# Attention with probabilities normalised first and results computed already turned, and a new order of the slabs, the transposes and VectorE's work around it

## The chip, the cores and the metric

The kernel runs on one core of a Trainium2 chip. The metric is device time in microseconds (us) of one execution. Before the change it is 1362.32 us, the median of three runs from 1361.89 to 1362.42. Columns of the timelines below are start, duration, engine, line of the kernel, operation, what it writes <- what it reads, shapes and count; in brackets stands the engine's idle time before it and what ended it. PE is TensorE (PEld its weight loads), DVE VectorE, ACT ScalarE, SP SyncE.

## The reference

Two transformer blocks of 256 tokens and 1024 columns in float32. The first has a mixer (pooling and a "forgetting" attention of 8 heads of 64) and an MLP; the second starts with a SwiGLU, then a mixer with attention of 8 heads of 128 over selected keys, and further layers that the change doesn't touch. Both attentions have this core (cut):

```python
s = einsum('bhqd,bhkd->bhqk', qb, k) * scale + bias     # bias: c_t - c_s, or a table and a selection
s = where(kpos <= qpos, s, NEG_INF)
p = softmax(s, axis=-1)
o = einsum('bhqk,bhkd->bhqd', p, v)                     # then (pool_out, o) @ w_out, or o @ a_w_out
```

## The kernel before

All weights pass through the core once, as 228 slabs of 128x2048. SyncE loads a slab into one of three raw buffers; ScalarE writes its high part (`hi`, L539), VectorE subtracts that from the slab for the low part (`lo`, L820); TensorE multiplies high x high, high x low and low x high (L1386 to L1388). `lo_done` counts the low parts: TensorE may use slab m when it stands at m + 1, and SyncE may load into the raw buffer of slab m when the low part three slabs before is done. Each engine runs its instructions in the order in which they are written; for the slabs that is set by calls of `splits.upto(m)`, which do all slabs below m that aren't done yet.

The attentions, att1 and att2, run over four groups: g = 0, 1 are tile 0 of 128 queries (heads 0 to 3 and 4 to 7, 128 keys), g = 2, 3 are tile 1 (256 keys). For a group TensorE does `scores(g)` into two banks of `acc`; VectorE adds bias and mask and takes the maxima (`maxima(g)`); ScalarE does the exponentials into `hid` (`exps(g)`, L668; groups 2 and 3 use the same place, so `exps(3)` waits until `turn_probs(2)` is done); TensorE transposes the probabilities (`turn_probs(g)`, L1830), ScalarE copies them to `ptf` (`turned(g)`, L681); TensorE multiplies them by the values (`values(g)`, L1845), and VectorE scales the result by the reciprocal of the exponentials' sum into `att` (`scaled(g)`, L1071 and L1076). TensorE turns `att` of a tile with the identity (`turn_att(t)`, L1859), and ScalarE and VectorE write high and low part into `xt` (L546, L837). The output product takes four slabs: `out_slab(out, t, j)` is slab j for tile t, 12 products of 512 columns; for t = 0 it waits for the slab's low part. For tile 1 `out_part` does the halves apart. att1's slabs are w_out (first at `end` = w_in.end), att2's are a_out (`end` = a_in.end); the two slabs behind these belong to the next stage. In `between` and `filler` other work is put in: the pool mixer in att1, the two tiles of V (`v_tile0`, `v_tile1`) in att2. Behind the output product VectorE adds it to `h` (L843 in att1, L881 in att2), and TensorE turns the sums for the next norm (`turn_group`, L1480).

## Time and profile before

| what | value |
|---|---|
| median of three runs | 1362.32 us |
| the profiled execution: time, span | 1361.84 us, 1359.9 us |
| TensorE busy | 1351.5 us, 99% of the span |
| VectorE busy | 939.2 us, 69% |
| ScalarE busy | 674.7 us, 50% |
| low parts of the slabs, L820 | 228, 519.9 us |
| high parts of the slabs, L539 | 228, 433.8 us |
| transposes of results, L1859 | 24, 3.3 us |
| share of the DMA engines, slabs | 48.4% |

The share of busy time says which engine sets the pace over the whole; what happens inside the two attentions (some 45 to 90 us and 541 to 590 us from the span's start) has to be read from the timelines of the engines, one against the other.

### The profile page before, as it was taken

How to read it: one execution, taken by the hardware profiler on the slowest of the kernel's cores; microseconds unless marked ns; L12 is line 12 of the kernel's file. 1: busy time of each engine (PE TensorE's matmuls, PEld its weight loads, DVE VectorE, ACT ScalarE, POOL GpSimd, SP SyncE). 2: the span in 40 equal slices, each digit the busy share in tenths (PEclk: the TensorE clock that was granted, in tenths of full speed). 3: DMA queues.
4: the chain of work that ended last, by engine and by line, in shares of the span. 5: the costliest groups of instructions: out<-in, count | busy, mean ns of one | idle time of the engine just before them, and what ended most of it. 6: DMA issues, size and time to landing. Idle time of an engine off the chain costs nothing. (4 is left out here: it accounts for less than half of the span.)

```text
span 1359.9 us, 18452 instructions
## 1 busy us (share of the span) xinstructions
PE 1351.5 (99%) x7481; PEld 1173.6 (86%) x7481; DVE 939.2 (69%) x1106; ACT 674.7 (50%) x842; POOL 49.7 (4%) x77
## 2 busy tenths in 40 slices
PE   9999999999999999999999999999999999999998
PEld 8888888898888899888888888888888888888886
DVE  7777556776666778866666766666768877676665
ACT  6525434364444542654444554445554444554443
POOL 1010000020000100020000000000000000000000
PEclk9999999999999999999999999999999999999999
DMA  8638464545555473346454454455473555465540
GB/s 317 252 134 308 152 242 155 217 147 225 189 197 195 147 263 125 124 171 248 186 186 186 155 217 186 186 188 215 161 272 120 218 205 200 155 229 199 192 155 31
DMA packets 38483, 260.07 MB, mean 191 GB/s; under 512 B 4449, under 2 KB 4625, under 8 KB 8705
## 3 DMA queue, kind: packets, MB, share of 16 engines
q1 hardware_dynamic: 34848, 244.50, 48.4%
q0 software_dynamic: 3552, 14.40, 3.0%
q8 instruction: 61, 1.00, 0.3%
q14 instruction: 22, 0.17, 0.0%
HBM read 257.81 MB, written 2.64 MB: 192 GB/s over the span
## 5 line engine op out<-in xcount | busy, mean ns | idle before, releaser
L820 DVE TENSOR_TENSOR wlo<-raw,whi 128x2048 fp32r<-128x2048 f32 x228 | 519.9, 2288 | 72.7 <-ACT whi L539 72.5
L539 ACT ACTIVATE whi<-raw 128x2048 fp32r<-128x2048 f32 x228 | 433.8, 1909 | 34.6 <-DMA raw<-slabs_dram 26.7
L1386 PE MATMUL acc<-whi,ht 128*128 128x512 f32 x544 | 214.2, 394 | 0.0
L1387 PE MATMUL acc<-wlo,ht 128*128 128x512 f32 x544 | 212.4, 390 | 0.0
L1388 PE MATMUL acc<-whi,ht 128*128 128x512 f32 x544 | 211.9, 389 | 0.0
L1615 PE MATMUL mm<-xt,whi 128*128 128x512 f32 x848 | 201.5, 390 | 0.0
L1615 PE MATMUL tp<-xt,whi 128*128 128x512 f32 x848 | 201.4, 390 | 0.0
L1615 PEld LDWEIGHTS tp<-xt,whi 128*128 128x128 f32 x848 | 158.5, 188 | 33.2 <-DVE hid L935 0.6
L1615 PEld LDWEIGHTS mm<-xt,whi 128*128 128x128 f32 x848 | 158.7, 188 | 33.0 <-DVE hid L935 0.3
L935 DVE TENSOR_TENSOR hid<-mm,hid 128x512 f32<-128x512 f32 x58 | 40.1, 691 | 190.9 <-ACT hid L602 190.9
L602 ACT ACTIVATE hid<-mm 128x512 f32<-128x512 f32 x58 | 34.6, 597 | 265.3 <-PE mm L1622 255.6
L612 ACT ACTIVATE ht<-hid 128x256 fp32r<-128x256 f32 (+1 forms) x116 | 54.4, 469 | 176.8 <-DVE hid L1004 121.4
L1388 PEld LDWEIGHTS acc<-whi,ht 128*128 128x128 f32 x544 | 102.1, 188 | 21.7
L1386 PEld LDWEIGHTS acc<-whi,ht 128*128 128x128 f32 x544 | 102.4, 188 | 19.3
L1387 PEld LDWEIGHTS acc<-wlo,ht 128*128 128x128 f32 x544 | 102.4, 188 | 18.6
L1622 PEld LDWEIGHTS mm<-xt,wlo 128*128 128x128 f32 x848 | 108.7, 191 | 4.1
L1622 PE MATMUL tp<-xt,wlo 128*128 128x256 f32 x848 | 110.3, 283 | 0.0
L1622 PE MATMUL mm<-xt,wlo 128*128 128x256 f32 x848 | 110.0, 283 | 0.0
L1622 PEld LDWEIGHTS tp<-xt,wlo 128*128 128x128 f32 x848 | 106.2, 192 | 0.9
L954 DVE TENSOR_TENSOR ht<-hid,ht 128x256 fp32r<-128x256 f32 (+1 forms) x116 | 56.8, 490 | 35.4 <-ACT ht L612 35.4
L559 ACT ACTIVATE xt<-acc,st 128x128 fp32r<-128x128 f32 x96 | 27.4, 368 | 61.6 <-PE acc L1480 61.6
L1386 PE MATMUL mm<-whi,xt 128*128 128x512 f32 x146 | 57.8, 396 | 0.0
(249 smaller groups left out, 1602.5 us busy)
## 6 DMA issues: line engine op xcount, KB each, us to landing
raw<-slabs_dram SPq DMA_DIRECT2D x228, 1024.0 KB, 4.9
vec<-vectors_dram POOLq DMA_DIRECT2D x12, 512.0 KB, 5.4
raw<-first_dram SPq DMA_DIRECT2D x8, 384.0 KB, 5.6
tables_dram<-table_dram POOLq DMA_DIRECT2D x1, 1536.0 KB, 9.3
hlf<-slabs_dram SPq DMA_DIRECT2D x1, 1024.0 KB, 7.8
vec<-forget_dram POOLq DMA_DIRECT2D x1, 1024.0 KB, 9.3
h<-x_dram POOLq DMA_DIRECT2D x2, 512.0 KB, 6.1
htf<-tables_dram POOLq DMA_DIRECT2D x1, 1024.0 KB, 8.8
```

What stands on the lines that cost most here:

```text
L539: nc.scalar.activation(whi[:, m % RING, :], raw[:, m % RAW, :], ACT.Copy).then_inc(hi_done, 1)
L559: ins = nc.scalar.activation(to[:, k, :], src[:, k, :], ACT.Copy, scale=st[:, at:at + 1])
L602: nc.scalar.activation(halves_of(unit_buf(c, i)), pair[:, :, SEQ:N], ACT.Copy)\
L612: nc.scalar.activation(to, src, ACT.Copy).then_inc(stg.hi_ready, 1)
L820: nc.vector.tensor_tensor(wlo[:, m % RING, :], raw[:, m % RAW, :], whi[:, m % RING, :], ALU.subtract).then_inc(lo_done, 1)
L935: nc.vector.tensor_tensor(halves_of(unit_buf(c, i)), pair[:, :, 0:SEQ], halves_of(unit_buf(c, i)), ALU.add).then_inc(stg.evac, 1)
L954: nc.vector.tensor_tensor(to, x, hi, ALU.subtract).then_inc(stg.ht_ready, 1)
L1386: nc.tensor.matmul(out, a[0], b[0], start=first, stop=False)
L1387: nc.tensor.matmul(out, a[0], b[1], start=False, stop=False)
L1388: return nc.tensor.matmul(out, a[1], b[0], start=False, stop=last)
L1615: nc.tensor.matmul(halves_of(bank(i, b)), col(f.up[c] + k // 4, k % 4, at_of(i, b), P)[0], xt[:, :, k, :], start=k == 0, stop=False)
L1622: ins = nc.tensor.matmul(bank(i, b)[:, 0:SEQ], col(f.up[c] + k // 4, k % 4, at_of(i, b), P)[1], xt[:, 0, k, :], start=False, stop=k == KD - 1)
```

## The change

The probabilities are divided by their sum before they are transposed (`normalized(g)`, in place in `hid`, 128x512 or 128x1024), so `turn_probs` now waits for VectorE (`norm_ready`). `values(g)` swaps its operands: the values are the weights, the transposed probabilities the moving side, so the result comes out turned, one tile of 128 columns for each head of att2 and for each pair of heads of att1 (in the lower and the upper 64 partitions). `turn_att`, `scaled` and the buffer `att` go away; ScalarE and VectorE write `xt` straight from the values' bank, by group (`to_xt(g)`). The order changes on all three engines:

```diff
+                def to_xt(g):
+                    src, k, n = turned_values(a, g)
+                    t = GROUPS[g][0]
+                    act.wait_ge(a.pv_ready, g + 1)
+                    nc.scalar.activation(xt[:, 0, k:k + n, t * P:(t + 1) * P], src.rearrange("p (i n) -> p i n", i=n),
+                                         ACT.Copy).then_inc(a.hi_ready, 1)
...
@@ -696,25 +698,30 @@
                     splits.upto(end + RING - 1)
                     between()
                     exps(3)
+                    to_xt(0)
+                    to_xt(1)
                     turned(2)
-                    to_xt(0)
+                    to_xt(2)
+                    turned(3)
                     splits.upto(end + RING)
-                    turned(3)
-                    to_xt(1)
+                    to_xt(3)
                     return
                 splits.upto(end + 1)
                 exps(0)
                 exps(1)
                 turned(0)
                 turned(1)
-                splits.upto(end + 4)
+                splits.upto(end + 2)
                 to_xt(0)
+                to_xt(1)
                 exps(2)
+                splits.upto(end + 3)
                 turned(2)
                 exps(3)
+                to_xt(2)
                 turned(3)
-                splits.upto(end + RING - 1)
-                to_xt(1)
+                splits.upto(end + 4)
+                to_xt(3)
                 splits.upto(end + RING)
 
...
+                def normalized(g):
+
+                    dve.wait_ge(a.p_ready, g + 1)
+                    r, keys = RS + 4 * g, P * (GROUPS[g][0] + 1)
                     step(nc.vector.reciprocal(st[:, REC:REC + 4], st[:, r:r + 4]))
...
+                    p = by_head(hid[:, place_of(g):place_of(g) + 4 * keys])
+                    nc.vector.tensor_tensor(p, p, spread(st[:, REC:REC + 4], [[1, 4], [0, keys]]), ALU.mult)\
+                      .then_inc(a.norm_ready, 1)
+                    dve.wait_ge(a.norm_ready, g + 1)
+
...
                 if a is att1:
                     maxima(0)
                     maxima(1)
                     evacuate(w_in, len(IN_UNITS) - 2, IN_UNITS[-2])
+                    normalized(0)
+                    normalized(1)
                     splits.upto(end + 2)
                     maxima(2)
                     between()
+                    normalized(2)
                     maxima(3)
-                    scaled(0)
-                    scaled(1)
+                    to_xt(0)
+                    to_xt(1)
+                    normalized(3)
                     splits.upto(end + 4)
-                    turned(0)
-                    scaled(2)
+                    to_xt(2)
                     splits.upto(end + RING - 1)
-                    scaled(3)
+                    filler()
+                    to_xt(3)
                     splits.upto(end + RING)
-                    filler()
-                    turned(1)
                     return
                 maxima(0)
                 maxima(1)
+                normalized(0)
+                normalized(1)
+                between()
                 splits.upto(end + 1)
-                between()
-                scaled(0)
-                scaled(1)
+                to_xt(0)
                 maxima(2)
-                turned(0)
+                to_xt(1)
+                normalized(2)
                 maxima(3)
                 filler()
+                splits.upto(end + 2)
+                normalized(3)
+                splits.upto(end + 3)
+                to_xt(2)
                 splits.upto(end + 4)
-                scaled(2)
-                scaled(3)
-                turned(1)
+                to_xt(3)
                 splits.upto(end + RING)
...
                 def turn_probs(g):
                     t, hh = GROUPS[g]
-                    pe.wait_ge(a.p_ready, g + 1)
+                    pe.wait_ge(a.norm_ready, g + 1)
...
                     v_ready(g)
                     if g >= 2:
 
...
+                        pe.wait_ge(a.xt_ready, g - 1)
+                    for pair in range(2):
+                        for i in (2 * pair, 2 * pair + 1):
+                            for kb in range(t + 1):
+                                p = place_of(g) + kb * N + i * P
+                                if a is att1:
+                                    out = mm[i % 2 * DH1:(i % 2 + 1) * DH1, g % 2, pair * P:(pair + 1) * P]
+                                else:
+                                    out = mm[:, g % 2, i * P:(i + 1) * P]
+                                ins = nc.tensor.matmul(out, value(kb, 4 * hh + i), ptf[:, p:p + P],
+                                                       start=kb == 0, stop=kb == t)
                     ins.then_inc(a.pv_ready, 1)
...
                     pool_unit(1, 1)
                     scores(3)
                     between()
-                    turn_probs(2)
                     pe.wait_ge(pool.xt_ready, 2)
+                    pe.wait_ge(a.p_ready, 3)
                     out_slab(out, 0, 0)
                     pe.wait_ge(pool.xt_ready, 4)
                     values(0)
                     values(1)
+                    turn_probs(2)
                     out_slab(out, 0, 1)
-                    turn_att(0)
                     values(2)
                     turn_probs(3)
+                    pe.wait_ge(a.xt_ready, 1)
                     out_slab(out, 0, 2)
                     values(3)
+                    pe.wait_ge(a.xt_ready, 2)
                     out_slab(out, 0, 3)
                     out_slab(out, 1, 0)
-                    turn_att(1)
                     out_slab(out, 1, 1)
-                    pe.wait_ge(a.xt_ready, 2)
+                    pe.wait_ge(a.xt_ready, 4)
...
                 values(0)
                 values(1)
                 scores(3)
-                filler(lambda: turn_att(0))
-
+                filler()
+
+                pe.wait_ge(a.xt_ready, 1)
+                pe.wait_ge(a.p_ready, 3)
+                out_slab(out, 0, 0)
+                out_slab(out, 0, 1)
                 turn_probs(2)
-
-                pe.wait_ge(a.xt_ready, tiles // 4)
-                out_slab(out, 0, 0)
+                pe.wait_ge(a.xt_ready, 2)
+                out_slab(out, 0, 2)
                 values(2)
                 turn_probs(3)
-                out_slab(out, 0, 1)
+                out_slab(out, 0, 3)
                 values(3)
-                out_slab(out, 0, 2)
-                turn_att(1)
-                out_slab(out, 0, 3)
-
-                pe.wait_ge(a.xt_ready, tiles // 4 + 1)
+
+                pe.wait_ge(a.xt_ready, 3)
                 out_part(out, 1, 0, 0)
                 out_part(out, 1, 1, 0)
-                pe.wait_ge(a.xt_ready, tiles // 2)
+                pe.wait_ge(a.xt_ready, 4)
                 out_part(out, 1, 2, 0)
                 turn_group(following, 0)
...
+            def v_tile1():
+
+                pe.wait_ge(att2.xt_ready, 1)
                 pe.wait_ge(a_in.evac, LAST_A - 1)
                 u = A_UNITS[LAST_A]
-                token_part(LAST_A % 2, u.m, u.i, range(4), release=True)
-                turn()
-                token_part(LAST_A % 2, u.m, u.i, range(4, KD), release=True)
+                token_part(LAST_A % 2, u.m, u.i, range(KD), release=True)
```

Left out are signatures, the removed `turn_att` and `tp_to_xt`, and `turned_values(a, g)`, which gives the bank of the values and the place in `xt`.

VectorE in att2, before, from the maxima of group 3 on: L1058 and L1065 end `maxima(3)`, L1140 evacuates the second tile of V, L820 are the low parts, L1071 and L1076 scale, L837 writes the low part of `xt`, L881 adds the output product to `h`.

```order
L1315 SCALAR_TENSOR_TENSOR acc<-acc,htf 128x1024 [waits att2_sc_ready]
L1317 TENSOR_TENSOR acc<-acc,reg 128x1024 [waits vector_step]
L1058 TENSOR_REDUCE st<-acc 128x4 [waits att2_p_ready,vector_step]
L1065 TENSOR_SCALAR st<-st 128x4 [waits vector_step]
L1140 TENSOR_SCALAR reg<-mm,st 128x512 [waits slab_used]
L820 TENSOR_TENSOR wlo<-raw,whi 128x2048 [waits hi_done] x3
L1071 RECIPROCAL st<-st 128x4 [waits att2_pv_ready]
L1076 TENSOR_TENSOR hlf<-mm,st 128x512 [waits att2_xtp_ready,vector_step]
...
L837 TENSOR_TENSOR xt<-tp,xt 128x4x128 [waits att2_hi_ready,att2_att_ready]
...
L820 TENSOR_TENSOR wlo<-raw,whi 128x2048 [waits hi_done] x2
L881 SCALAR_TENSOR_TENSOR h<-acc,h 128x512 [waits a_out_acc_ready] x2
```

The same piece after the change; L1059 and L1066 end `maxima(3)`, L1072 and L1074 are `normalized(3)`, L827 are the low parts of the slabs, L1082 is `to_xt`, L882 the sum.

```order
L1059 TENSOR_REDUCE st<-acc 128x4 [waits att2_p_ready,vector_step]
L1066 TENSOR_SCALAR st<-st 128x4 [waits vector_step]
L1146 TENSOR_SCALAR reg<-mm,st 128x512 [waits slab_used]
L827 TENSOR_TENSOR wlo<-raw,whi 128x2048 [waits hi_done]
L1072 RECIPROCAL st<-st 128x4 [waits att2_p_ready]
L1074 TENSOR_TENSOR hid<-hid,st 128x1024 [waits vector_step]
L827 TENSOR_TENSOR wlo<-raw,whi 128x2048 [waits hi_done,att2_norm_ready]
L1082 TENSOR_TENSOR xt<-mm,xt 128x4x128 [waits att2_hi_ready]
L827 TENSOR_TENSOR wlo<-raw,whi 128x2048 [waits hi_done]
L1082 TENSOR_TENSOR xt<-mm,xt 128x4x128 [waits att2_hi_ready]
L827 TENSOR_TENSOR wlo<-raw,whi 128x2048 [waits hi_done] x2
L882 SCALAR_TENSOR_TENSOR h<-acc,h 128x512 [waits a_out_acc_ready] x2
```

The low parts of the second to the fourth slab of a_out stood together behind L1140; now the second stands there, the third behind `normalized(3)`, the fourth behind `to_xt(2)`, and the next stage's two behind `to_xt(3)`.

TensorE in att2, before, from `turn_probs(2)` on, the first row of each piece: L1830 are transposes of the probabilities, L1386 the first product of an output slab, L1845 the values, L1859 the transposes of the results.

```order
L1830 MATMUL tp<-idf,hid 128x128 [waits att2_xt_ready,att2_pt_ready,att2_p_ready]
...
L1386 MATMUL acc<-whi,xt 128x512 [waits lo_done,att2_xt_ready]
...
L1845 MATMUL mm<-reg,hlf 128x128 [waits att2_att_ready,a_in_evac,att2_pt_ready]
...
L1830 MATMUL tp<-idf,hid 128x128 [waits att2_pt_ready,att2_p_ready]
...
L1386 MATMUL acc<-whi,xt 128x512 [waits lo_done]
...
L1845 MATMUL mm<-reg,hlf 128x128 [waits att2_att_ready,a_in_evac,att2_pt_ready]
...
L1386 MATMUL acc<-whi,xt 128x512 [waits lo_done]
...
L1859 MATMUL tp<-idf,hlf 128x128 [waits att2_xt_ready,att2_att_ready]
```

And after (L1831, L1392, L1851):

```order
L1392 MATMUL acc<-whi,xt 128x512 [waits lo_done,att2_p_ready,att2_xt_ready]
...
L1392 MATMUL acc<-whi,xt 128x512 [waits lo_done]
...
L1831 MATMUL tp<-idf,hid 128x128 [waits att2_pt_ready,att2_norm_ready]
...
L1831 MATMUL tp<-idf,hid 128x128 [waits att2_pt_ready]
...
L1392 MATMUL acc<-whi,xt 128x512 [waits lo_done,att2_xt_ready]
...
L1851 MATMUL mm<-hlf,reg 128x128 [waits att2_xt_ready,a_in_evac,att2_pt_ready]
...
L1831 MATMUL tp<-idf,hid 128x128 [waits att2_pt_ready,att2_norm_ready]
...
L1392 MATMUL acc<-whi,xt 128x512 [waits lo_done]
```

The first two output slabs of tile 0 went ahead of the transposes of group 2, the third ahead of the values of group 2; the transposes of results are gone.

## Rows read from the trace of the kernel before

**Rows 1.** The page: busy time and share of TensorE; loads of slabs, us to landing.

```profile
PE 1351.5 (99%) x7481; PEld 1173.6 (86%) x7481; DVE 939.2 (69%) x1106; ACT 674.7 (50%) x842; POOL 49.7 (4%) x77
...
raw<-slabs_dram SPq DMA_DIRECT2D x228, 1024.0 KB, 4.9
```

**Rows 2.** Timeline of TensorE in attention 2.

```profile
548.46 1.03 PE L1830 MATMUL tp<-idf,hid 128*128 128x128 f32 x8
549.33 1.89 PE L2105 MATMUL acc<-reg 128*128 128x256 f32 x8
551.06 1.95 PE L1845 MATMUL mm<-reg,hlf 128*128 128x128 f32 x16
552.84 1.89 PE L2105 MATMUL acc<-reg 128*128 128x256 f32 x8
...
561.76 0.48 PE L1386 MATMUL acc<-whi,xt 128*128 128x512 f32 x1
...
564.62 1.95 PE L1845 MATMUL mm<-reg,hlf 128*128 128x128 f32 x16
...
582.26 0.62 PE L1480 MATMUL acc<-idf,h 128*128 128x128 f32 x4
```

**Rows 3.** Timeline of VectorE in attention 2.

```profile
546.65 0.17 DVE L1065 TENSOR_SCALAR st<-st 128x4 f32<-128x4 f32 x1
...
552.15 0.18 DVE L1071 RECIPROCAL st<-st 128x4 f32<-128x4 f32 x1 [2.48 <-PE mm L1845]
552.36 0.69 DVE L1076 TENSOR_TENSOR hlf<-mm,st 128x512 f32<-128x512 f32 x1
...
554.05 1.23 DVE L1315 SCALAR_TENSOR_TENSOR acc<-acc,htf 128x1024 f32<-128x1024 f32 x1
...
557.84 0.17 DVE L1065 TENSOR_SCALAR st<-st 128x4 f32<-128x4 f32 x1
...
563.64 0.74 DVE L1140 TENSOR_SCALAR reg<-mm,st 128x512 f32<-128x512 f32 x1
564.30 6.68 DVE L820 TENSOR_TENSOR wlo<-raw,whi 128x2048 fp32r<-128x2048 f32 x3
...
581.48 1.28 DVE L881 SCALAR_TENSOR_TENSOR h<-acc,h 128x512 f32<-128x512 f32 x2
```

**Rows 4.** Timeline of ScalarE in attention 2.

```profile
548.15 0.21 ACT L668 ACTIVATION_READ_ACCUMULATOR hid<-acc,st 128x1 f32 x1
...
558.92 0.48 ACT L668 ACTIVATE hid<-acc,st 128x256 f32<-128x256 f32 x1
...
560.62 0.23 ACT L668 ACTIVATION_READ_ACCUMULATOR hid<-acc,st 128x1 f32 x1
561.66 1.09 ACT L681 ACTIVATE hlf<-tp 128x512 f32<-128x512 f32 x2 [0.81 <-PE tp L1830]
...
571.42 1.92 ACT L539 ACTIVATE whi<-raw 128x2048 fp32r<-128x2048 f32 x1 [3.23 <-DMA raw<-slabs_dram]
```

**Rows 5.** Timeline of TensorE in attention 1.

```profile
45.16 1.26 PE L2031 MATMUL acc<-reg 64*128 64x128 f32 x16
...
62.73 1.04 PE L1830 MATMUL tp<-idf,hid 128*128 128x128 f32 x8
...
66.57 1.89 PE L1845 MATMUL mm<-reg,hlf 128*128 128x64 f32 x16
```

**Rows 6.** Timeline of ScalarE in attention 1.

```profile
67.50 0.47 ACT L668 ACTIVATE hid<-acc,st 128x256 f32<-128x256 f32 x1 [3.73 <-DVE st L1063]
...
69.31 1.09 ACT L681 ACTIVATE hlf<-tp 128x512 f32<-128x512 f32 x2
```

**Rows 7.** Windows: us; busy PE, PEld, DVE, ACT, POOL; granted clock; DMA; GB/s.

```profile
1353.00:1354.00 1.00, 0.70 (x4) 0.23 (x2) 0.20 (x1) 0.88 (x3) 0.00 (x0) 1.00 0.47 176
...
1357.00:1358.00 1.00, 0.00 (x0) 0.00 (x0) 0.00 (x0) 0.07 (x1) 0.00 (x0) 0.52 0.37 135
```

**Rows 8.** One line's instructions: ns min/median/max, first and last start in us.

```profile
L1941 PE MATMUL acc<-wlo x8: 628/628/792, 1.5 to 4.7; 128*128 128x512 f32 x8
```

More of the change, by code:

```diff
@@ L290, in build @@
         GROUPS = [(t, hh) for t in range(TT) for hh in range(2)]
-        ptf, att = hlf[:, 0, :], hlf[:, 1, :]
+        ptf = hlf[:, 0, :]
         gate_raw = reg[:, U1:U1 + KD * GATE_W]
@@ L315, in place_of, with turned_values @@
             return N * g if GROUPS[g][0] == 0 else 0
+        def turned_values(a, g):
+            hh = GROUPS[g][1]
+            tiles = 2 if a is att1 else 4
+            return mm[:, g % 2, 0:tiles * P], (4 if a is att1 else 0) + hh * tiles, tiles
         def key_blocks(g):
@@ L541, in _ @@
             splits = Splits(hi, SLABS)
-            def tp_to_xt(ready, g, k, t, done):
-                act.wait_ge(ready, g + 1)
-                nc.scalar.activation(xt[:, 0, k:k + 4, t * P:(t + 1) * P], by_head(tp[:, g % 2, :]),
-                                     ACT.Copy).then_inc(done, 1)
             def xt_hi(n, g):
@@ L654, in gelu_gate, with attention @@
                 ins.then_inc(mixb.gate_ready, 1)
-            def attention(a, tiles, base, end, between=None):
+            def attention(a, end, between=None):
                 def exps(g):
@@ L682, in turned @@
                                              tp[:, n % 2, :], ACT.Copy).then_inc(a.pt_ready, 1)
-                def to_xt(t):
-                    for j in range(tiles // 4):
-                        tp_to_xt(a.xtp_ready, tiles // 4 * t + j, base + 4 * j, t, a.hi_ready)
+                def to_xt(g):
[4 more added lines that the diff above has]
+                                         ACT.Copy).then_inc(a.hi_ready, 1)
                 if a is att1:
@@ L749, in pooled @@
                                          scale=st[:, PSC + g:PSC + g + 1]).then_inc(pool.hi_ready, 1)
-            attention(att1, WIDTH // P, WIDTH // P, w_in.end, pooled)
+            attention(att1, w_in.end, pooled)
             norm(n0, squares=False)
@@ L772, in _ @@
                     relus(INDEX_AFTER[n])
-            attention(att2, D // P, 0, a_in.end)
+            attention(att2, a_in.end)
             norm(n3)
@@ L1044, in normalize_v, with attention @@
                   .then_inc(vln.done, 1)
-            def attention(a, width, tiles, base, end, post, between, filler):
+            def attention(a, end, post, between, filler):
                 def maxima(g):
@@ L1244, in first_sums @@
                 layer_stats(l0, 0)
-            attention(att1, DH1, WIDTH // P, WIDTH // P, w_in.end, forget_and_mask, pooled, first_sums)
+            attention(att1, w_in.end, forget_and_mask, pooled, first_sums)
             layer_rest(l0, n0, 0, 0)
@@ L1317, in bias_and_select @@
                 step(nc.vector.tensor_tensor(s, s, spread(sel, [[0, 4], [1, keys]]), ALU.add))
-            attention(att2, DH2, D // P, 0, a_in.end, bias_and_select,
+            attention(att2, a_in.end, bias_and_select,
                       lambda: evacuate(a_in, LAST_A - 1, A_UNITS[LAST_A - 1]),
@@ L1799, in fused, with attention @@
                     tail_by_tile()
-            def attention(a, score, value, width, out, between, filler, following, v_ready):
-                tiles = HEADS * width // P
+            def attention(a, score, value, out, between, filler, following, v_ready):
                 def scores(g):
@@ L1824, in turn_probs @@
                             pe.wait_ge(a.pt_ready, n - 1)
-                        if g == (3 if a is att1 else 2) and kb < tiles // 4:
-                            pe.wait_ge(a.xt_ready, kb + 1)
                         for i in range(4):
@@ L2125, in _ @@
                                                          V2 + kb * D + (head + 1) * DH2],
-                      DH2, a_out, v_tile0, v_tile1, n3, v_ready)
+                      a_out, v_tile0, v_tile1, n3, v_ready)
             fused(ffb, f_ffb, n3, n4)
```

50 lines of the change are left out of this document (9 added, 41 removed).

## Prediction

> **What bounds the kernel now.** I read the page first: TensorE is busy for 1351.5 of 1359.9 us [rows 1], so whatever lengthens or shortens TensorE's own sequence moves the end, and a wait that is put into it is paid in full. Then I read the two attention stretches as timelines, engine by engine. In attention 2 TensorE goes from the first transposes of the probabilities (`turn_probs(0)` and `(1)`, 548.46) to the first transposes of the next norm (L1480, 582.26) without a gap that the rows show [rows 2]. The engine with no room there is VectorE: scaling, `maxima`, evacuation and three low-part subtractions (L820) stand one behind the other from 552.15 to 571 [rows 3]. These subtractions are what TensorE needs: `out_slab(0, j)` waits for the low part of weight slab j of a_out. I call those slabs a0 to a3, and the first two of the next stage b0 and b1. Before, the low parts of a1 to a3 come in one piece of 6.68 us from 564.30, ahead of everything that hangs on tile 1 [rows 3]. The change takes this piece apart.
>
> **Attention 2: where the new order leaves TensorE waiting.** I follow the chain on the clock of the profile before; attention 1 only shifts it.
>
> Up to `maxima(2)` little changes. `maxima(1)` ends at 546.82 [rows 3]; the exponentials of group 1 end at 548.36 [rows 4]. Normalising a 128x512 group costs a reciprocal and a product, 0.18 and 0.69 us by the scaling's rows, about 0.9 with the step between them [rows 3], so group 1 is normalised at 549.3. TensorE's second half of the first transposes, which could have gone on at 548.9, waits some 0.5 us for it. Then 0.66 for the evacuation (563.64 to 564.30) and 2.28 for the low part of a0 (6.68 for three, with small overlaps) bring VectorE to 552.3 [rows 3]. TensorE meanwhile does `scores(2)` (1.73) and the first half of `values` (0.9 of 1.78) and is there at 552.6 [rows 2]; ScalarE's copy of 128x512 (0.6, by L681's pair of that size, 1.09 with their overlap [rows 4]) and VectorE's subtraction (0.69) end at 554.1. So `maxima(2)` starts at 554.1, where it starts today, 554.05 [rows 3].
>
> From there on every step waits for the one before it:
> - `maxima(2)` takes 3.96 (554.05 to 558.01) [rows 3], `exps(2)` 1.93 (558.92 to 560.85) [rows 4]: 560.0. `normalized(2)` works on 128x1024, so 0.21 + 1.23, the 1.23 taken from L1315's row of that size [rows 3]: 561.5. `maxima(3)` 3.96 and the evacuation 0.66: 566.1. Only now the low part of a1, 2.28: **568.3**. TensorE, at 552.6 half through the first `values`, still has their other half (0.9), `scores(3)` (1.7, as `scores(2)`), the 24 products of V's tile 1 and the 12 of `out_slab(0,0)` (2.86 for 12 by the next point): it is there at 563.8 and waits **4.5 us** for a1.
> - `out_slab(0,1)` takes 2.86 (561.76 to 564.62) and `turn_probs(2)` 0.87 (548.46 to 549.33) [rows 2]: 572.1. `out_slab(0,2)` needs the low part of a2, and that now stands on VectorE behind `normalized(3)`, which needs `exps(3)`, which may overwrite the probabilities only after `turn_probs(2)`. So: the second copy of `turned(2)` 0.6 (L681's pair again), `exps(3)` 1.93 [rows 4], `normalized(3)` 1.44, low part of a2 2.28: **578.6**. TensorE waits **6.5 us**.
> - `out_slab(0,2)` 2.86 and `values(2)` 1.78 end at 583.25, `turn_probs(3)` at 584.1. `out_slab(0,3)` needs a3. ScalarE's high part of a3 is now behind `turned(3)`, so: both copies of `turned(3)` to 585.2, high part 1.92 (L539's row) [rows 4], low part 2.28: **589.4**. A wait of **5.2 us**.
> - `out_slab(0,3)` 2.86 and `values(3)` 1.78: 594.0. `to_xt(3)` on ScalarE 0.6, its high part of b0 1.92, then VectorE's low parts of b0 and b1 (4.5) stand ahead of the sum L881 (0.69, its pair 1.28 [rows 3]): 601.9. Half of tile 1's products, 4.3, cover part; TensorE waits **3.7 us** more before L1480.
>
> L1480 starts at 582.26 today [rows 2] and at 601.9 then: **+19.6 us**. The 16 transposes of results that leave (about 1.7 at 0.87 for eight [rows 2]) are in this figure, since TensorE's gain only makes it wait longer. The loads are not in it: SyncE asks for a slab when the low part three before it is done, so for a3 at 552.3, b0 at 568.3 and b1 at 578.6, and with 4.9 us to landing [rows 1] each lies there long before ScalarE reads it (585, 594.7, 596.7). Bounds: each of some twenty handovers may take 0.1 more, +2; copies shorter than their stand-ins, -1.5.
>
> **The clock.** The only long stretch in this trace in which TensorE does nothing is at the end: it is last busy between 1353 and 1354, and between 1357 and 1358 the granted clock is at 0.52, so mostly at its lower level of 1.2 GHz [rows 7]. Waits of 4.5, 6.5 and 5.2 us are longer than this, so I expect a fall after each; the 3.7 may go either way. What a fall costs: at the kernel's start eight products of 512 columns start 0.457 us apart (1.5 to 4.7), though the column of the granted clock reads 1.00 there, against 0.238 in a slab (2.86 for 12) [rows 2, 8]; 8 x 0.22 is 1.75 us, and it lies on the chain, since the slab product and the transposes or values behind a wait are what the next wait hangs on. Three falls: **+5.2**, from 0 (none) to 7.0 (four), and more if the clock stays low longer than it did at the start.
> The Trainium skill ("TensorE: Matmul & The Clock Gate", HAM oscillation) says that waits between bursts of products drop the clock to half, and that the burst behind the wait pays. The rows at the end of the program agree; by this rule all four waits would cost, 7.0 in place of 5.2.
>
> **Attention 1.** Here the low parts stay well ahead of TensorE, and the terms are small. Eight transposes of results leave: -0.9. `turn_probs(2)` (1.04 busy [rows 5]) fills today a wait for the pool's values and is moved behind `values(1)`, onto the path: +0.9. The values' products keep their number (48, by 2 passes) but have 64 columns of weights in place of 128, alternating between the halves of the array's columns. No row shows that shape. The nearest is `scores(0)` and `(1)`, which alternate between halves of its rows with 128 moving columns too: 16 in 1.26 against 16 of today's values in 1.89 [rows 5]; three groups, -1.9. Bounds: no overlap, 0 and then some for the switches; the full half, -2.8. New wait: `exps(3)` starts 1.44 later than 67.50 [rows 6], behind `normalized(2)`, and two copies (at most 1.1) stand ahead of `turned(2)`, which ends today at 70.40; so 72.9, where TensorE is at `values(2)` at about 71.5: +1.4. Sum **-0.5**, from -1.4 to +1.1.
> The Trainium skill ("TensorEngine Tiling", Performance Considerations and Key Properties) promises up to twice the pace for exactly this swap with two column tiles, but says that a change of mode drains the engine. The row of scores stands between the two; by the page's full factor the sum here would be -1.4.
>
> **Sum.** 19.6 + 5.2 - 0.5 = 24.3 us. Against the profiled execution's 1361.84 (span 1359.9 and 1.9 around it) that is 1386.1; the median of the runs shown, 1362.32, is 0.5 above this execution, so **1386.6 us**.
>
> **Rivals.**
> - *The waits come, the clock stays up*: 1362.3 + 19.1 = 1381.4. For it: no wait of 4 to 7 us between products is in this trace, only the end. Against: the clock there fell in less than 5 us.
> - *The clock stays low through the stretches between the waits* (about 4.5 us of work each, doubled, four times): up to +16 in place of 5.2, so 1390 to 1397. Against: at the start eight products were enough.
> - *Part of the waits only*: the wait for a1 is paid and the steps behind it overlap more than I see, 1362.3 + 4.5 + 1.75 - 0.5 = 1368, with each further wait that comes 5 us more, up to 1380. Against: each handover is a semaphore in the code with one thing in front of it.
> - *Not slower*: VectorE keeps up, TensorE never waits, and what remains is TensorE's own saving: 24 transposes (-2.6), values (-1.9), `turn_probs(2)` (+0.9), 1358.7. This decides at 563.8: if the low part of a1 is there by then, and a2's and a3's without tile 1. I find a1 4.5 us late, and still some 3 us late were the normalising free; so this needs an order other than the one built.
>
> **How the numbers follow.** Forecast, waits with two to four falls (1383 to 1391): 0.58. Waits without falls (1380 to 1383): 0.17. Clock low for longer (over 1391): 0.10. Part of the waits: 0.10. Not slower: 0.05. The range from 1380 to 1392 holds the first two and the lower edge of the third, about 0.8. A measurement here can tell 0.2%, 2.7 us, from no change: faster 0.03, same 0.02, slower 0.95.
>
> **What would show it.** In the profile after: TensorE idle four times in attention 2, three times until VectorE's low part (L827 there) with about 4.5, 6.5 and 5 us, then until the sum (L882 there) with about 4; the granted clock below 1 in the slices behind; `maxima(2)` at its old time less attention 1's gain; values of attention 1 in 1.2 to 1.3 per 16. Wrong would be: no idle before `out_slab(0,2)`; waits of ScalarE for slabs that haven't landed; or attention 1 moved by more than 1.5 either way.

## The result and the profile after

The changed kernel takes 1388.86 us (median of 5 runs, 1388.43 to 1389.38) against 1361.89 before (5 runs, 1361.57 to 1362.42). It is slower by 27.0 us; the ratio is 1.0197, 95% interval 1.0186 to 1.0207. The prediction of 1386.6, with a range from 1380 to 1392, held; it started from 1362.32, the median of three runs, 0.4 above that of the five. The profiled executions have spans of 1386.5 and 1359.9 us.

The page of the kernel after shows at once that the time is not spent on more work. This is TensorE's line of part 1, then TensorE and its granted clock in the 40 slices of part 2 (34.7 us each):

```profile
PE 1356.4 (98%) x7457; PEld 1174.3 (85%) x7457; DVE 942.5 (68%) x1108; ACT 675.3 (49%) x844; POOL 52.3 (4%) x77
...
PE   9999999999999999679999999999999999999998
...
PEclk9999999999999999799999999999999999999999
```

TensorE has 24 instructions fewer than in [rows 1], its transposes of results, and is still busy for 4.9 us longer. In the two slices from 554.6 to 623.9 us, which hold the end of attention 2, its busy share falls to 6 and 7 tenths, and in the first of them the granted clock to 7 tenths; its other slices are 9 and, at the end, 8, as they are before.

The timeline of TensorE after, attention 2 (start, us, engine, line, operation, in brackets the idle time ahead and what ended it):

```profile
548.87 0.66 PE L1831 MATMUL tp<-idf,hid 128*128 128x128 f32 x4 [0.37 <-DVE hid L1074]
...
567.72 0.79 PE L1392 MATMUL acc<-whi,xt 128*128 128x512 f32 x1 [4.76 <-DVE wlo L827]
...
580.44 0.76 PE L1392 MATMUL acc<-whi,xt 128*128 128x512 f32 x1 [6.51 <-DVE wlo L827]
...
593.78 0.79 PE L1392 MATMUL acc<-whi,xt 128*128 128x512 f32 x1 [4.92 <-DVE wlo L827]
...
607.54 1.11 PE L1486 MATMUL acc<-idf,h 128*128 128x128 f32 x4 [3.53 <-DVE h L882]
...
610.69 0.60 PE L1486 MATMUL acc<-idf,h 128*128 128x128 f32 x4
```

Before, the stretch had no gap [rows 2]. Now there are four large ones, ahead of slabs 1, 2 and 3 of the output product, each ended by VectorE's low part of that slab, and one ahead of the next norm's transposes, ended by the sum. L1480 of before (582.26) is L1486 here: 607.54. The second of these groups of transposes comes at 610.69; before it is this row of the same view:

```profile
584.11 0.60 PE L1480 MATMUL acc<-idf,h 128*128 128x128 f32 x4
```

That is 26.6 later, the difference of the spans: behind it nothing more is lost or given back.

The second part of the loss is the speed of what stands behind each wait. Windows of the kernel after, one for the burst behind each of the four (columns as in [rows 7]):

```profile
567.72:572.89 5.17, 5.17 (x13) 4.01 (x13) 0.00 (x0) 0.00 (x0) 0.00 (x0) 0.51 0.58 203
...
580.44:585.69 5.25, 5.25 (x12) 4.09 (x13) 0.00 (x0) 0.00 (x0) 0.00 (x0) 0.50 0.54 200
...
593.78:597.97 4.19, 4.19 (x13) 3.34 (x14) 0.00 (x0) 0.00 (x0) 0.00 (x0) 0.66 0.69 250
...
607.54:610.69 3.15, 3.15 (x11) 2.63 (x11) 1.36 (x5) 1.14 (x4) 0.00 (x0) 0.56 1.03 421
```

A slab product took 2.86 us before (561.76 to 564.62, [rows 2]); here the three take 5.17, 5.25 and 4.19, and the granted clock of the first two is 0.51 and 0.50, the lower of its two levels, 1.2 in place of 2.4 GHz. From the first transposes of the norm to the second it takes 3.15 in place of 1.85 (582.26 to 584.11). The slow stretch behind the second wait goes on into the values of group 2, the next rows of TensorE's timeline:

```profile
585.69 2.29 PE L1851 MATMUL mm<-hlf,reg 128*128 128x128 f32 x16
587.82 1.04 PE L1831 MATMUL tp<-idf,hid 128*128 128x128 f32 x8
```

They take 2.13 us up to the transposes in place of 1.78 before (564.62 to 566.40), with a granted clock of 0.83. Over their old times all this is 2.31 + 2.39 + 0.35 + 1.33 + 1.30 = 7.7 us.

### The profile page after: what moved, and what is told of

Same layout as the page of the kernel before. It is cut to its first block and busy times, and to the rows that moved or that the text cites. A ratio compares the mean times of both kernels' runs of the same rounds, so it can differ in the third digit from the quotient of the medians.

```text
span 1386.5 us, 18406 instructions
## 1 busy us (share of the span) xinstructions
PE 1356.4 (98%) x7457; PEld 1174.3 (85%) x7457; DVE 942.5 (68%) x1108; ACT 675.3 (49%) x844; POOL 52.3 (4%) x77
## 5 line engine op out<-in xcount | busy, mean ns | idle before, releaser
L827 DVE TENSOR_TENSOR wlo<-raw,whi 128x2048 fp32r<-128x2048 f32 x228 | 520.1, 2288 | 76.4 <-ACT whi L544 76.2
L544 ACT ACTIVATE whi<-raw 128x2048 fp32r<-128x2048 f32 x228 | 434.0, 1909 | 28.1 <-DMA raw<-slabs_dram 20.6
L1392 PE MATMUL acc<-whi,ht 128*128 128x512 f32 x544 | 214.3, 394 | 0.0
L1392 PEld LDWEIGHTS acc<-whi,ht 128*128 128x128 f32 x544 | 102.4, 188 | 19.2
L1393 PEld LDWEIGHTS acc<-wlo,ht 128*128 128x128 f32 x544 | 102.4, 188 | 18.6
L1392 PE MATMUL mm<-whi,xt 128*128 128x512 f32 x146 | 57.7, 395 | 0.0
```

The source lines that it names most:

```text
L544: nc.scalar.activation(whi[:, m % RING, :], raw[:, m % RAW, :], ACT.Copy).then_inc(hi_done, 1)
L827: nc.vector.tensor_tensor(wlo[:, m % RING, :], raw[:, m % RAW, :], whi[:, m % RING, :], ALU.subtract).then_inc(lo_done, 1)
L1392: nc.tensor.matmul(out, a[0], b[0], start=first, stop=False)
L1393: nc.tensor.matmul(out, a[0], b[1], start=False, stop=False)
```

## Experiments

The theory is the prediction's: the 27 us are four waits that the new order of VectorE and ScalarE makes in attention 2, and the granted clock behind them; neither the early normalising nor the turned products nor attention 1 costs anything to speak of. The rivals are that the mechanism itself doesn't fit into VectorE's time in any order, that tile 1's chain of probabilities holds TensorE up by itself, and that the slow products are not the clock. The medians of before, measured beside the experiments, were 1362.0 and 1362.1 us.

| kernel | us | waits of TensorE in attention 2 over 0.5 us |
|---|---|---|
| before | 1361.9 | none |
| after | 1388.9 | 4.76, 6.51, 4.92, 3.53 |
| attention 1 alone | 1361.5 | none |
| low parts early | 1370.3 | 5.30, 2.32 |
| waits filled | 1381.0 | 0.66, 0.73, 0.83, 0.58 |
| turn_probs(2) first | 1378.7 | 0.62, 3.00, 0.71, 4.92, 3.53 |
| high parts early | 1387.0 | 5.27, 6.50, 2.74, 3.54 |
| other order in attention 2 | 1361.1 | 0.68 |
| and in attention 1 | 1359.7 | 0.67 |
| heads in another order in attention 1 | 1389.8 | 4.75, 6.50, 4.92, 3.50 |

### Attention 1 alone

The code of attention 1 is the changed one; attention 2 keeps before's functions on each engine.

```diff
-            attention(att2, a_in.end)
+            attention_before(att2, D // P, 0, a_in.end)
```

> Attention 1 as in the changed kernel, attention 2 with all its code as before. Theory A (all of the loss is in attention 2; attention 1 gains a little): L1480's time in attention 2 comes some 0.55 us earlier than before, no wait of TensorE over 1 us there, granted clock 1.00; time 1361.3 us (1360.6 to 1362.0), that is 0.6 under before. Rival (the prices of attention 1's new shape are hidden in the sum and come out without attention 2's waits): 1363 or more.

Measured: 1361.51 us (11 runs), ratio 0.9995 [0.9986, 1.0004]. The timeline of TensorE shows the norm's first transposes behind attention 2, which before start at 582.26:

```profile
581.77 0.62 PE L1637 MATMUL acc<-idf,h 128*128 128x128 f32 x4
```

They come 0.49 us earlier. So attention 1 costs nothing that these runs show, and the whole loss is in attention 2. The gain of half a microsecond is seen in the trace; the runs alone can't tell it from nothing.

### The low parts ahead of tile 1

VectorE makes the low parts of a1 to a3 in one piece, as before the change, and ScalarE their high parts ahead of exps(2). TensorE's order stays.

```diff
@@ ScalarE
                 to_xt(1)
+                splits.upto(end + 4)
                 exps(2)
-                splits.upto(end + 3)
                 turned(2)
...
-                splits.upto(end + 4)
+                splits.upto(end + RING - 1)
                 to_xt(3)
@@ VectorE
                 filler()
-                splits.upto(end + 2)
+                splits.upto(end + 4)
                 normalized(3)
-                splits.upto(end + 3)
                 to_xt(2)
-                splits.upto(end + 4)
                 to_xt(3)
```

> The changed kernel, but in attention 2 the low parts of a1, a2 and a3 stand in one piece behind V's evacuation on VectorE, as before the change, and ScalarE makes the high parts of a2 and a3 ahead of exps(2); TensorE's order is the changed one. Theory A (the waits for a2 and a3 come from their places in VectorE's and ScalarE's order, not from tile 1's chain): the wait ahead of slab 1 stays at 4.8 us with its slow burst, those ahead of slabs 2 and 3 go, the wait for the sum is some 2 us; low parts end at 572.1, L1486 at 590.5 in place of 607.5; time 1372 us (1370 to 1374). Rival (tile 1's probabilities and values hold TensorE up by themselves): waits of 4 us or more remain behind slab 1, now ended by copies or values, and the time stays over 1376.

Measured: 1370.28 us, ratio 1.0061 [1.0047, 1.0075]. The timelines of TensorE, and of VectorE below it:

```profile
568.49 0.80 PE L1390 MATMUL acc<-whi,xt 128*128 128x512 f32 x1 [5.30 <-DVE wlo L827]
...
590.41 0.66 PE L1484 MATMUL acc<-idf,h 128*128 128x128 f32 x4 [2.32 <-DVE h L882]
```
```profile
566.16 6.68 DVE L827 TENSOR_TENSOR wlo<-raw,whi 128x2048 fp32r<-128x2048 f32 x3
576.68 0.18 DVE L1072 RECIPROCAL st<-st 128x4 f32<-128x4 f32 x1 [3.84 <-ACT hid L667]
```

The waits ahead of slabs 2 and 3 are gone, the wait for the sum is shorter, and the time is 18.6 us under the changed kernel's. VectorE now waits 3.84 us for exps(3), which is the chain of tile 1, and TensorE doesn't feel it. So it is the places of the low parts, and of the high parts that they need, that made these two waits, and the rival, that tile 1's chain does it, falls. The wait ahead of slab 1 was expected at 4.8 and is 5.30: exps(2) stands behind the high parts here, the last of which waits 1.19 us for its load, and VectorE waits 2.46 us for exps(2) where it waited 1.41 in the changed kernel.

### Products of no use in the waits

```diff
                 out_slab(out, 0, 0)
+                warm(tp[:, 1, :], 18)
                 out_slab(out, 0, 1)
                 turn_probs(2)
                 pe.wait_ge(a.xt_ready, 2)
+                warm(mm[:, 1, :], 25)
                 out_slab(out, 0, 2)
                 values(2)
                 turn_probs(3)
+                warm(mm[:, 1, :], 18)
                 out_slab(out, 0, 3)
...
                 out_part(out, 1, 2, 0)
+                warm(mm[:, 0, :], 13)
                 turn_group(following, 0)
```

`warm` issues that many products of a slab's first row with 512 columns into a bank that is free there.

> The changed kernel with products that compute nothing of use put into TensorE's four waits in attention 2 (18, 25, 18 and 13 of 512 columns, into banks that are free there); their result is overwritten. Theory A (the waits cost 20 us themselves and some 7.7 us more by the granted clock behind them): the waits shrink to under 1 us of idle each, the bursts behind them go at 0.227 us per product, granted clock near 1.00; time 1381.2 us (1380 to 1383). Rival (the slow products behind the waits are not the clock, or they lie beside the chain): the bursts stay slow, or the time stays within 2 us of 1388.9.

Measured: 1381.04 us, ratio 1.0139 [1.0126, 1.0153]. Windows over the bursts behind the same four waits:

```profile
568.03:570.90 2.87, 2.87 (x13) 2.32 (x14) 0.00 (x0) 0.00 (x0) 0.00 (x0) 1.00 0.61 194
578.33:581.20 2.87, 2.87 (x12) 2.36 (x13) 0.00 (x0) 0.00 (x0) 0.00 (x0) 1.00 0.64 191
588.97:591.80 2.83, 2.83 (x12) 2.33 (x13) 0.00 (x0) 0.00 (x0) 0.00 (x0) 1.00 0.62 179
601.44:603.31 1.87, 1.87 (x10) 1.57 (x11) 0.55 (x2) 1.14 (x4) 0.00 (x0) 1.00 1.02 407
```

TensorE does more work than in the changed kernel and ends 7.8 us earlier by the medians, 7.3 by the spans (1379.2 against 1386.5). The slab products are back at 2.87, 2.87 and 2.83 with the granted clock at 1.00. The values of group 2 are back at 1.78 (581.23 to 583.01). The clock's share of the 27 us is therefore 7.3 to 7.8, which fits the 7.7 added up above; the waits' own is the other 19 to 20.

### turn_probs(2) ahead of slab 0

```diff
                 filler()
+                turn_probs(2)
                 pe.wait_ge(a.xt_ready, 1)
                 pe.wait_ge(a.p_ready, 3)
                 out_slab(out, 0, 0)
                 out_slab(out, 0, 1)
-                turn_probs(2)
                 pe.wait_ge(a.xt_ready, 2)
                 out_slab(out, 0, 2)
```

> The changed kernel with one move on TensorE alone: in attention 2 turn_probs(2) stands ahead of slab 0 in place of behind slab 1. Theory A (the longest wait, 6.5 us ahead of slab 2, is a loop: low part of a2 behind normalized(3) behind exps(3) behind turn_probs(2), which stands behind slab 1, which waits for a1): the wait ahead of slab 1 shrinks to 3.1 us, that ahead of slab 2 to under 1 us, that ahead of slab 3 stays at some 5 us; L1486 at 595 to 597.5; time 1377.5 us (1375 to 1380). Rival (a2's low part is late for its place behind maxima(3) and a1, whatever TensorE does first): the wait ahead of slab 2 stays over 4 us and the time over 1384.

Measured: 1378.74 us, ratio 1.0121 [1.0107, 1.0135]. TensorE's timeline:

```profile
568.47 0.50 PE L1392 MATMUL acc<-whi,xt 128*128 128x512 f32 x1 [3.00 <-DVE wlo L827]
...
572.23 0.47 PE L1392 MATMUL acc<-whi,xt 128*128 128x512 f32 x1 [0.71 <-DVE wlo L827]
...
582.81 0.79 PE L1392 MATMUL acc<-whi,xt 128*128 128x512 f32 x1 [4.92 <-DVE wlo L827]
...
597.54 0.68 PE L1486 MATMUL acc<-idf,h 128*128 128x128 f32 x4 [3.53 <-DVE h L882]
```

One group of eight transposes moved on one engine takes 10.1 us away. The longest wait was a loop: TensorE waits for a2's low part, VectorE has it behind normalized(3), that needs exps(3) on ScalarE, that needs turn_probs(2), and that stood on TensorE behind slab 1, which waited for a1. With the loop cut, a2 is 0.71 us late in place of 6.51, and the later two waits are as long as they were. What the clock takes behind them is not the same: behind 4.92 us, slab 3 takes 5.16 us here, with a granted clock of 0.52, and 4.19 in the changed kernel.

### High parts early on ScalarE alone

```diff
                 to_xt(1)
+                splits.upto(end + 4)
                 exps(2)
-                splits.upto(end + 3)
...
                 turned(3)
-                splits.upto(end + 4)
                 to_xt(3)
```

> The changed kernel with one move on ScalarE alone: in attention 2 the high parts of a2 and a3 stand ahead of exps(2), in place of behind it and behind turned(3). Theory A (the wait ahead of slab 3 ends with the high part of a3, 1.9 us, and its low part, 2.3 us, one behind the other): the low part starts behind the subtraction of group 2's results, 2.1 us earlier, and the wait of 4.9 us becomes 2.8; with or without the slow burst behind it, 1386.8 down to 1385 us (1384 to 1387.5); the three other waits as in the changed kernel. Rival (a3's low part hangs on something else, the load among it): no change, 1388.9.

Measured: 1387.00 us, ratio 1.0181 [1.0168, 1.0195], 1.9 us under the changed kernel. TensorE's first and sixth product of slab 3, and VectorE's rows ahead of it:

```profile
591.48 0.49 PE L1391 MATMUL acc<-whi,xt 128*128 128x512 f32 x1 [2.74 <-DVE wlo L826]
...
592.80 0.63 PE L1393 MATMUL acc<-whi,xt 128*128 128x512 f32 x1
```
```profile
588.53 0.69 DVE L1081 TENSOR_TENSOR xt<-mm,xt 128x512 fp32r<-128x512 f32 x1 [7.94 <-ACT xt L687]
589.14 2.28 DVE L826 TENSOR_TENSOR wlo<-raw,whi 128x2048 fp32r<-128x2048 f32 x1
```

The low part now follows the subtraction without a gap and the wait is 2.74, as expected; the third wait was indeed ScalarE's high part behind turned(3). Not expected was that the wait ahead of slab 1 grows to 5.27, by the same load ahead of exps(2) as with the low parts early. The slow products didn't go away with the shorter wait: slab 3 begins at full pace and falls to the lower level after a few products.

### The same mechanism in another order

Attention 2 keeps all the changed operations; their order is another on each of the three engines.

```diff
@@ ScalarE
+                splits.upto(end + 3)
                 exps(2)
-                splits.upto(end + 3)
+                splits.upto(end + 4)
                 turned(2)
                 exps(3)
                 to_xt(2)
+                splits.upto(end + RING - 1)
                 turned(3)
-                splits.upto(end + 4)
-                to_xt(3)
                 splits.upto(end + RING)
+                to_xt(3)
@@ VectorE
                 to_xt(1)
+                splits.upto(end + 2)
                 normalized(2)
-                maxima(3)
                 filler()
-                splits.upto(end + 2)
-                normalized(3)
+                maxima(3)
                 splits.upto(end + 3)
-                to_xt(2)
+                normalized(3)
                 splits.upto(end + 4)
-                to_xt(3)
+                to_xt(2)
                 splits.upto(end + RING)
+                to_xt(3)
@@ TensorE
                 turn_probs(0)
-                turn_probs(1)
                 scores(2)
+                turn_probs(1)
...
                 out_slab(out, 0, 0)
-                out_slab(out, 0, 1)
                 turn_probs(2)
+                out_slab(out, 0, 1)
+                values(2)
                 pe.wait_ge(a.xt_ready, 2)
                 out_slab(out, 0, 2)
-                values(2)
                 turn_probs(3)
```

> The changed kernel's normalising, products and copies, all of them, with another order in attention 2: VectorE makes a1's low part ahead of normalized(2), V's evacuation and a2's ahead of and behind maxima(3), a3's, b0's and b1's each ahead of the subtraction of results that it stood behind; ScalarE makes the high parts one step earlier; TensorE does scores(2) between turn_probs(0) and (1), turn_probs(2) behind slab 0, values(2) ahead of slab 2, turn_probs(3) behind it. Theory A (the 26.6 us are the order's; normalising early and turned results cost nothing by themselves): no wait of TensorE over 1 us in attention 2, the 16 transposes of results saved; L1486 at 581.2 against 582.26 before; time 1360.9 us (1359.5 to 1363). Rival (normalising on VectorE puts 5 us into a chain that has no room, in any order): waits of 3 us or more in all stay, 1365 or more.

Measured: 1361.05 us (11 runs), ratio 0.9993 [0.9984, 1.0002]. TensorE's timeline has one wait left and reaches the norm 0.85 us ahead of before:

```profile
569.09 0.47 PE L1393 MATMUL acc<-whi,xt 128*128 128x512 f32 x1 [0.68 <-DVE wlo L828]
...
581.41 0.60 PE L1487 MATMUL acc<-idf,h 128*128 128x128 f32 x4
```

This is the run that separates the mechanism from its order. Normalising early and turning the results cost nothing that 11 runs can tell; 27.8 us lie between two orders of the same instructions.

### And in attention 1

```diff
@@ ScalarE
-                    exps(3)
                     to_xt(0)
                     to_xt(1)
                     turned(2)
+                    exps(3)
@@ VectorE (normalized(2) stands ahead of the pool's products in `pooled`)
-                    between()
-                    normalized(2)
+                    between(lambda: normalized(2))
@@ TensorE
                     between()
+                    turn_probs(2)
...
                     values(1)
-                    turn_probs(2)
                     out_slab(out, 0, 1)
                     values(2)
-                    turn_probs(3)
-                    pe.wait_ge(a.xt_ready, 1)
                     out_slab(out, 0, 2)
-                    values(3)
+                    turn_probs(3)
                     pe.wait_ge(a.xt_ready, 2)
                     out_slab(out, 0, 3)
+                    values(3)
```

> The kernel of the run before, and in attention 1 normalized(2) between the second copy of the pool's values and their products on VectorE, turn_probs(2) back into TensorE's hole there, results of groups 0 and 1 copied and turned(2) ahead of exps(3), values(2) behind slab 1, turn_probs(3) behind slab 2, values(3) behind slab 3. Theory A (what the change loses in attention 1 are turn_probs(2) on the path, 0.87, and the wait at values(2), 0.97): both go, the wait ahead of slab 0 grows by some 0.4; 1.4 us under the run before, 1359.5 us (1358 to 1361.5), so under the kernel before by 0.2%. Rival (the wait goes to turn_probs(3), behind exps(3)): the same as the run before within 0.5 us.

Measured: 1359.67 us (11 runs), 1.4 under the run before, ratio to before 0.9982 [0.9973, 0.9991]. This version is faster than the kernel before and the changed one, than the kernel before by 0.18% (0.09 to 0.27). In TensorE's timeline of attention 1 the hole ahead of slab 0 is used and the wait ahead of values(2) is gone:

```profile
63.53 1.09 PE L1832 MATMUL tp<-idf,hid 128*128 128x128 f32 x8 [0.21 <-DVE hid L1075]
...
71.37 1.15 PE L1852 MATMUL mm<-hlf,reg 128*64 128x128 f32 x16
```

### Heads in another order in attention 1

Attention 1's values alternate between the two halves of the array's columns; here two products in a row, in tile 1 four, use the same half, where it was one, in tile 1 two. Each product runs as two passes, so 16 in a row of the timeline are 8 products. The rest is the changed kernel.

```diff
-                    for pair in range(2):
-                        for i in (2 * pair, 2 * pair + 1):
+                    for i, pair in ((0, 0), (2, 1), (1, 0), (3, 1)) if a is att1 else ((0, 0), (1, 0), (2, 1), (3, 1)):
```

> The changed kernel, but attention 1's values take their heads in the order 0, 2, 1, 3, so that two products (in tile 1 four) in a row use the same half of the array's columns. Theory A (16 products take 1.1 us in place of 1.7 because neighbours in different halves run beside each other): 16 products of L1851's place in attention 1 take about 1.5 us, the time grows by 0.4 to 1.2 us to 1389.6. Rival (64 columns of weights are quicker by themselves, or products in one half overlap as well): 1.1 us per 16 as in the changed kernel and its time.

Measured: 1389.79 us, 0.9 above the changed kernel. TensorE's timeline in attention 1, values of tile 0 and then of tile 1, twice:

```profile
66.43 1.15 PE L1851 MATMUL mm<-hlf,reg 128*64 128x128 f32 x16
...
72.23 1.58 PE L1851 MATMUL mm<-hlf,reg 128*64 128x128 f32 x16 [0.87 <-ACT hlf L680]
...
77.52 1.58 PE L1851 MATMUL mm<-hlf,reg 128*64 128x128 f32 x16
```

In tile 1, 16 passes take 1.58 in place of 1.15, twice 0.43. Of the 0.74 us that they gain over the 1.89 of before [rows 5], 0.43 hang on how often neighbours lie in different halves. The rest may be the shape, or the one change of halves that is left in a group; and whether it is the products themselves that overlap or the loads of their weights, these rows don't tell.

## The prediction, step by step

**The four waits: right, each within 0.3 us.** Forecast were 4.5, 6.5, 5.2 and 3.7 us; the trace has 4.76, 6.51, 4.92 and 3.53, each ended by the instruction that was named. That the second fits to 0.01 is in part luck: the terms listed for it (0.6 + 1.93 + 1.44 + 2.28) add up to 6.25. VectorE after (timeline):

```profile
553.42 1.22 DVE L1321 SCALAR_TENSOR_TENSOR acc<-acc,htf 128x1024 f32<-128x1024 f32 x1
...
565.38 2.28 DVE L827 TENSOR_TENSOR wlo<-raw,whi 128x2048 fp32r<-128x2048 f32 x1
576.53 0.18 DVE L1072 RECIPROCAL st<-st 128x4 f32<-128x4 f32 x1 [8.86 <-ACT hid L667]
...
578.00 2.29 DVE L827 TENSOR_TENSOR wlo<-raw,whi 128x2048 fp32r<-128x2048 f32 x1
588.65 0.69 DVE L1082 TENSOR_TENSOR xt<-mm,xt 128x512 fp32r<-128x512 f32 x1 [8.36 <-ACT xt L687]
591.43 2.29 DVE L827 TENSOR_TENSOR wlo<-raw,whi 128x2048 fp32r<-128x2048 f32 x1 [2.09 <-ACT whi L544]
...
602.39 4.49 DVE L827 TENSOR_TENSOR wlo<-raw,whi 128x2048 fp32r<-128x2048 f32 x2 [1.11 <-ACT whi L544]
606.80 1.28 DVE L882 SCALAR_TENSOR_TENSOR h<-acc,h 128x512 f32<-128x512 f32 x2
```

`maxima(2)` starts at 553.42 against 554.05 [rows 3], its old time less attention 1's gain. a1's low part ends at 567.66 (forecast 568.3 on the clock of before, that is 567.75 here). Then VectorE, the engine without room before, is idle for 8.86 us, because exps(3) waits for turn_probs(2); that is the loop of the second wait. For a3 it waits for ScalarE's high part (L544), as forecast, and no wait of ScalarE for a load took its place. The engine that was full is now the one that waits: the order, not the amount of work, sets the end. That the small wait ahead of turn_probs(1) would be some 0.5 was also right (0.37).

**The chain of attention 2 without the clock: right.** Forecast 19.6. From L1480 at 582.26 to L1486 at 607.54 are 25.28 us, plus 0.55 of attention 1's gain, less the slow bursts up to there (2.31 + 2.39 + 0.35 + 1.33): 19.5. With the waits filled the same difference, measured at the clock's upper level, is 19.4 (601.44, less 0.32 by which that execution enters later, less 582.26, plus 0.55).

**The clock: right in kind, too small.** Forecast were three falls at 1.75, 5.2 us, with 7.0 for four as the bound. It fell behind all four waits, and the falls cost 2.31, 2.74 (with the values of group 2), 1.33 and 1.30, in all 7.7. The step that failed is this term, 2.5 us short, for two reasons. The fourth fall, 1.30, was left out of the sum. And the eight slow products at the kernel's start [rows 8] were taken for the length of every slow stretch, though the column of the granted clock reads 1.00 there, so that it isn't shown that the clock made them slow. In the slab behind 4.76 us eleven products of twelve went at the lower level, behind 6.51 us all twelve and part of the values, behind 4.92 us only six. That the mean of the four, 1.9, is near 1.75 is therefore luck. Less the 0.1 to 0.2 by which the chain was forecast too long, this is the 2.3 us by which the forecast lies under the measured time. The Trainium skill ("TensorE: Matmul & The Clock Gate", HAM oscillation) says that after a long idle stretch the next burst starts at half the clock; the rows behind these four waits agree, and the run with filled waits shows that the pay comes back when the waits are not idle. One row differs: with the heads in another order, behind a wait of 4.75 us, two products went at full pace before the clock fell (568.17 to 568.75).

**Attention 1: the sum right, one term off.** Forecast -0.5, measured: the norm's transposes behind attention 1 start 0.55 earlier (first fence after, second before).

```profile
66.78 1.09 PE L1851 MATMUL mm<-hlf,reg 128*64 128x128 f32 x16
67.81 1.09 PE L1831 MATMUL tp<-idf,hid 128*128 128x128 f32 x8
68.66 0.47 PE L1392 MATMUL acc<-whi,xt 128*128 128x512 f32 x1
...
72.64 1.15 PE L1851 MATMUL mm<-hlf,reg 128*64 128x128 f32 x16 [0.97 <-ACT hlf L680]
73.71 1.09 PE L1831 MATMUL tp<-idf,hid 128*128 128x128 f32 x8
...
89.59 0.66 PE L1486 MATMUL acc<-idf,h 128*128 128x128 f32 x4
```
```profile
71.57 1.90 PE L1845 MATMUL mm<-reg,hlf 128*128 128x64 f32 x16
73.30 1.04 PE L1830 MATMUL tp<-idf,hid 128*128 128x128 f32 x8
...
90.14 0.60 PE L1480 MATMUL acc<-idf,h 128*128 128x128 f32 x4
```

A group of 16 goes from 1.73 (71.57 to 73.30) to 1.07 (72.64 to 73.71), three groups some -2.0, forecast -1.9. turn_probs(2) costs 0.85 on the path (67.81 to 68.66), forecast 0.9. The wait ahead of values(2) is 0.97 where 1.4 was forecast, and each group starts 0.3 behind the last slab product in place of 0.2. These last two nearly cancel. Rows of 16 passes take 1.09 to 1.15 us, less than the 1.2 to 1.3 named as a sign. The range's upper end of +1.1 was added up too low: with no gain from the values the terms give +1.4.

**The rivals.** *The clock stays up* falls with the windows (0.50 and 0.51), *the clock low for longer* was nearer to the truth than the forecast in its first two bursts, where it outlasted eight products and, behind the second, the slab, but slab 3 got through in 4.19 us and nothing behind 610.69 is late, so it ends under the 1390 that this rival begins at; *part of the waits* falls with all four there. *Not slower* was said to need another order than the one built; the run with another order is that case, 1361.05 us, and together with attention 1's order 1359.67, near the 1358.7 that was worked out for it.

## What to carry to other kernels

Before operands are moved ahead of a bound engine's work, walk the loop of who waits for whom through all in-order queues: here each queue looked sensible alone, and one group of transposes behind the wrong product was worth 10 us. Work that TensorE needs and that depends on nothing but its load (weight splits) belongs into the holes where VectorE waits for another engine, ahead of the work that depends on a long chain. A wait of TensorE can cost more than its length, because what follows can run at half the clock; read the granted clock in the window behind each wait before pricing it.

## What the chip showed that was not expected

- How long a wait is didn't decide alone whether the clock fell. Behind 3.00 us (with turn_probs(2) first) the slab went at full pace, 568.47 to 571.52 with the granted clock at 1.00; behind 2.74 us (high parts early) it began at full pace and fell within the slab. These are the two windows, and between them that of slab 3 with turn_probs(2) first, behind 4.92 us:

```profile
568.47:571.52 3.05, 3.05 (x12) 2.17 (x12) 2.98 (x3) 0.00 (x0) 0.00 (x0) 1.00 0.58 201
...
582.81:587.97 5.16, 5.16 (x13) 4.05 (x14) 0.00 (x0) 0.00 (x0) 0.00 (x0) 0.52 0.57 203
```
```profile
591.48:595.90 4.42, 4.42 (x13) 3.47 (x14) 0.00 (x0) 0.00 (x0) 0.00 (x0) 0.63 0.73 237
```

  The last window takes in 0.1 us of the values behind the slab. Why 2.74 us paid and 3.00 didn't, and why a wait of 4.92 us cost slab 3 2.3 us with turn_probs(2) first and 1.33 in the changed kernel, isn't settled by these runs.
- Products with 64 columns of weights gain most when neighbours lie in different halves of the array's columns: 16 passes take 1.09 us when every product changes the half, 1.15 when every second does, 1.58 when four in a row share a half, 1.89 in the full width before [rows 5]. The Trainium skill ("TensorEngine Tiling", Key Properties) says that changing the mode drains the engine; the trace has about 0.1 us more per group, 0.31 from the last slab product to the first value in place of 0.22 (66.47 to 66.78 after, 66.35 to 66.57 before). That the drain is what takes it isn't shown.
- Products of no use kept the clock: 74 of them in the waits gave 7.3 us back by the spans, 7.8 by the medians, and the chain of waits was no longer for them (19.4 us against 19.5).
